# A bias table expanded from DRAM to DRAM, and the first attention loads on two queues, in a hybrid encoder kernel

## The diff under test

In the feature stage the extended table `ext` is stored as it is, six rows of 768 values, to a DRAM scratch `rel_ext`. The expansion by query is then a DMA from that scratch to `bias_rows`, with the same overlapping rows; GpSimd waits for the small store, and for the expansion only at its end. In the attention the loads of a tile are two functions; for tile 0, ScalarE's queue issues both query loads and the rows of v, ahead of the bias, and SyncE's queue the four loads of keys. For later tiles SyncE issues all seven, as before.

```diff
@@ project_features, gpsimd
-                by_query = bass.AP(ext[:].tensor, ext[:].offset + P - 1, [list(ext[:].ap[0]), [-1, P], [1, WIN]])
-                pool.dma_start(d["bias_rows"], by_query).then_inc(ext_stored, 16)
+                pool.dma_start(d["rel_ext"], ext[:]).then_inc(ext_stored, 16)
                 pool.wait_ge(ext_stored, 16)
+                by_query = bass.AP(d["rel_ext"].tensor, P - 1, [[WIN + P, HEADS], [-1, P], [1, WIN]])
+                pool.dma_start(d["bias_rows"], by_query).then_inc(bias_stored, 16)
...
                 step(NG - 2, 0, NG // 2 - 1)
+                pool.wait_ge(bias_stored, 16)
@@ attention
+        def load_queries(eng, b, p):
+
+            done = smp_loaded if b.smp else loaded[p]
+            cols = tile_rows(b.t)
+            for part, at in (("qk_hi", 0), ("qk_lo", HD)):
+                dst = q_smp[at:at + HD, :, :] if b.smp else q[at:at + HD, p, :, :]
+                eng.dma_start(dst.bitcast(F32), by_head[part][:, 0:HEADS, cols]).then_inc(done, 16)
+            blk = slice(b.t, b.t + 1) if isinstance(b.t, int) else bass.ds(b.t, 1)
+            eng.dma_start(v[:b.nq, blk, :], d["v_rows"][cols, :].rearrange("(a p) w -> p a w", a=1)).then_inc(done, 16)
+
+        def load_keys(eng, b, p):
+            done = smp_loaded if b.smp else loaded[p]
+            cols = tile_rows(b.t)
+            for part, k_part in (("qk_hi", k_hi), ("qk_lo", k_lo)):
+                for at in (0, HD):
+                    eng.dma_start(k_part[at:at + HD, :, cols].bitcast(F32), by_head[part][:, HEADS:, cols]).then_inc(done, 16)
...
@@ attention, sync
                 def load(b, p):
...
-                load(Band(0), 0)
+                    load_queries(sp, b, p)
+                    load_keys(sp, b, p)
+
+                load_keys(sp, Band(0), 0)
@@ attention, scalar
+                load_queries(act, Band(0), 0)
                 act.dma_start(bias[:], d["bias_rows"].rearrange("h p c -> p h c")).then_inc(bias_loaded, 16)
```

More of the change, by code:

```diff
@@ L427, in project_features @@
         state_stored = m.sem("state_stored")
-        table_loaded, ext_done, ext_stored = m.sem("table_loaded"), m.sem("ext_done"), m.sem("ext_stored")
+        table_loaded, ext_done, ext_stored, bias_stored = m.sem("table_loaded"), m.sem("ext_done"), m.sem("ext_stored"), m.sem("bias_stored")
         def width(g):
@@ L863, in tile_count @@
             return each * (b.t // 2 + ahead) if isinstance(b.t, int) else each // 2 * (b.t - p) + each * ahead
+        by_head = {name: d[name].rearrange("(h f) c -> f h c", f=HD) for name in ("qk_hi", "qk_lo")}
+        def load_queries(eng, b, p):
[12 more added lines that the diff above has]
+                    eng.dma_start(k_part[at:at + HD, :, cols].bitcast(F32), by_head[part][:, HEADS:, cols]).then_inc(done, 16)
         with nc.Block() as block:
@@ L867, in _ @@
             def _(sp):
-                by_head = {name: d[name].rearrange("(h f) c -> f h c", f=HD) for name in ("qk_hi", "qk_lo")}
                 def load(b, p):
[L873 to L883, removed]
-                load(Band(0), 0)
+                    load_queries(sp, b, p)
+                    load_keys(sp, b, p)
+                load_keys(sp, Band(0), 0)
                 def step(before, cur, after, p):
```

## The computation

```python
def rel_bias_lookup(table, rel):
    idx = jnp.clip(rel, A_REL_MIN, A_REL_MAX) - A_REL_MIN
    return table[:, idx].astype(jnp.float32)

# band_attention_prompt: 64 queries against 576 keys
s = jnp.einsum('bcqhd,bckhd->bchqk', qc, kb).astype(jnp.float32) * ATT_SCALE
rel = jnp.arange(CHUNK)[:, None] + A_PAST_ROWS - jnp.arange(A_BAND)[None, :]
s = s + rel_bias_lookup(table, rel)[None, None]
s = jnp.where(valid[None, :, None, None, :], s, -jnp.inf)
p = jax.nn.softmax(s, axis=-1).astype(vb.dtype)
o = jnp.einsum('bchqk,bckhd->bcqhd', p, vb)
```

## The kernel as it stood

| | us |
|---|---|
| median of 3 runs | 2827.87 |
| lowest, highest | 2824.92, 2832.82 |
| profiled execution | 2825.89 |
| its span | 2824.4 |
| TensorE busy in it | 2564.3 (91%) |
| VectorE busy | 1637.9 (58%) |
| ScalarE busy | 1056.2 (37%) |
| GpSimd busy | 166.9 (6%) |

### Profiler output for the unedited kernel

How to read it: one execution, slowest core, us unless ns; L and a number is a source line. 1 busy time by engine, 2 the same in 40 slices (tenths; PEclk the granted TensorE clock), 3 DMA queues, 4 the chain that set the end, 5 groups by cost and what they waited for, 6 DMA issues and landing times. The chain is left out here.

```text
span 2824.4 us, 47012 instructions
## 1 busy us (share of the span) xinstructions
PE 2564.3 (91%) x15072; PEld 2355.3 (83%) x15072; DVE 1637.9 (58%) x3297; ACT 1056.2 (37%) x1997; POOL 166.9 (6%) x245
## 2 busy tenths in 40 slices
PE   6999469995999787995999999999999979999998
PEld 5888469995998775884899989999999968888885
DVE  5342236444777676665899986667766654333333
ACT  4543222222665113232455554445555542111110
POOL 0000100001000570110000000000000000000000
PEclk9999779997999898997999999999999989999999
DMA  5443533226543645444777779887788744322321
GB/s 198 141 151 118 164 107 103 84 72 153 126 113 72 178 140 196 155 162 154 259 244 244 243 249 291 258 259 250 238 260 256 248 164 144 93 78 78 93 78 51
DMA packets 411909, 470.47 MB, mean 167 GB/s; under 512 B 37968, under 2 KB 345154, under 8 KB 411794
## 3 DMA queue, kind: packets, MB, share of 16 engines
q1 hardware_dynamic: 396578, 416.47, 47.8%
q0 software_dynamic: 14448, 50.77, 5.8%
q10 hardware_dynamic: 784, 1.97, 0.2%
HBM read 312.51 MB, written 157.55 MB: 166 GB/s over the span
## 5 line engine op out<-in xcount | busy, mean ns | idle before, releaser
L2289 PE MATMUL fu_ps_a<-fu_x_hi,fu_w 128*128 128x354 f32 (+1 forms) x1056 | 348.2, 330 | 46.0 <-ACT fu_part L2066 16.7
L2291 PE MATMUL fu_ps_a<-fu_x_hi,fu_w 128*128 128x354 f32 (+1 forms) x1056 | 346.6, 328 | 0.0
L2290 PE MATMUL fu_ps_a<-fu_x_lo,fu_w 128*128 128x354 f32 (+1 forms) x1056 | 346.0, 328 | 0.0
L107 PE MATMUL fd_ps_y<-fd_w_hi,fd_h_hi 128*128 128x512 f32 (+1 forms) x748 | 293.0, 392 | 17.0 <-DVE fd_h_lo L2478 17.0
L108 PE MATMUL fd_ps_y<-fd_w_lo,fd_h_hi 128*128 128x512 f32 (+1 forms) x748 | 292.4, 391 | 0.0
L109 PE MATMUL fd_ps_y<-fd_w_hi,fd_h_lo 128*128 128x512 f32 (+1 forms) x748 | 292.0, 390 | 0.0
L107 PE MATMUL pf_ps_y<-pf_xt_hi,pf_w_hi 128*128 128x304 f32 (+1 forms) x728 | 222.8, 306 | 48.4 <-ACT pf_qk_hi L571 46.2
L2478 DVE TENSOR_TENSOR fd_h_lo<-fd_h_raw,fd_h_hi 128x256 fp32r<-128x256 f32 (+1 forms) x187 | 77.7, 416 | 312.3 <-ACT fd_h_hi L2450 312.2
L2289 PEld LDWEIGHTS fu_ps_a<-fu_x_hi,fu_w 128*128 128x128 f32 x1056 | 201.1, 190 | 54.2 <-ACT fu_part L2066 17.7
L2450 ACT CAST fd_h_hi<-fd_h_raw 128x256 fp32r<-128x256 f32 (+1 forms) x187 | 74.9, 401 | 405.5 <-PE fd_ps_y L109 398.7
L109 PE MATMUL pf_ps_y<-pf_xt_hi,pf_w_lo 128*128 128x304 f32 (+1 forms) x728 | 222.0, 305 | 0.0
(11 more groups left out here) (322 smaller groups left out, 5776.0 us busy)
## 6 DMA issues: line engine op xcount, KB each, us to landing
fu_w<-fu_w_split SPq DMA_DIRECT2D x176, 512.0 KB, 4.5
fu_w_raw<-ffn_w_in SPq DMA_DIRECT2D x132, 512.0 KB, 5.7
fu_w_split<-fu_w SPq DMA_DIRECT2D x44, 1024.0 KB, 4.6
fd_h_raw<-h_t SPq DMA_DIRECT2D x176, 128.0 KB, 2.1
h_t<-fu_val SPq DMA_DIRECT2D x88, 176.0 KB, 1.9
fd_raw<-ffn_w_out SPq DMA_DIRECT2D x22, 512.0 KB, 4.7
x_rows<-pr_xr SPq DMA_DIRECT2D x16, 512.0 KB, 2.8
xt<-pr_xt SPq DMA_DIRECT2D x16, 512.0 KB, 4.0
```

The source lines that it names most:

```text
L107: pe.matmul(out, lhs_hi, rhs_hi, start=first, stop=False)
L2289: pe.matmul(out, wh, xh, start=first and k == 0, stop=False, skip_group_check=True)
L2290: pe.matmul(out, wh, xl, start=False, stop=False, skip_group_check=True)
L2291: last = pe.matmul(out, wl, xh, start=False, stop=k == KH - 1, skip_group_check=True)
```

## Measured

New time over old: 0.9829, so faster.

| | before | after |
|---|---|---|
| median, us | 2830.06 (4 runs) | 2780.96 (4 runs) |
| lowest, highest | 2824.92, 2832.82 | 2776.24, 2785.73 |
| span of the profiled execution | 2824.4 | 2782.3 |

After/before is 0.9829, with a 95% interval of 0.9803 to 0.9854: the kernel became 41 to 56 us faster.

The account below looks back on a forecast made before the run. The prediction took stores, not arithmetic, to bound the feature projection where the change acts. Its terms, 46 - 12 + 3 = 37 us gained, with 0 for the attention, gave 2791 us, range 2780 to 2808.

Parts of the forecast that it names:

- ScalarE's wait during the store: Feature stage: ScalarE cannot evacuate the next product until the stores of the two ahead land, 65.5 us.
- about six engines of sixteen: Feature stage, old store of the bias rows: DMA engines 0.40 busy at 63 GB/s while little else moves.
- 10 to 25 us for the copy: Feature stage: time of the DRAM to DRAM copy, depending on engines sharing it; the same 1,920 KB loaded in 9.5 us.
- about 12 us of the wait of 46.2 us: Feature stage: TensorE's remaining wait, as first evacuations still need storing and some stores queue behind the copy.
- some 8 us later than the old store: Feature stage: the copy's later start, which puts it after most of the first stores.
- The clock: Feature stage: TensorE resumes at half clock after standing still; avoiding this gains about 3 us.
- the new queues: Attention's first loads: same bytes in another order, queries earlier, bias about 2 us later; 0, within 4 us either way.
- GpSimd's wait: Feature stage: GpSimd waits 58.4 us for the old store and no longer waits for the expansion; no separate gain counted.

## Afterwards

### Why the prediction was right, and where its sizes were off

**The main cause.** The old store of the bias rows read six adjacent partitions of SBUF and held GpSimd for 58.4 us. Beside it the stores of queries and keys, which share the DMA engines with it, landed late: the low parts after 20.6 us (median of six, longest 34.8 us), in the same stretch after the change after 2.3 us. ScalarE could not reuse its two buffers, and TensorE, whose banks were not emptied, waited 46.2 us. With the expansion read from DRAM the copy lands 18.6 us after its issue (the old store 59.5 us), TensorE waits 6.8 us, and the feature stage is 40.7 us shorter in the profiled executions. With this part of the change alone the kernel took 2785.06 us, against 2780.96 us with all of it and 2829.48 us without. The prediction gave ScalarE's wait during the store as 65.5 us; four waits of 58.5 us in sum fall there, the rest comes later, which changes nothing in its sum.

**Why the old store was slow.** The prediction took it to run on about six engines of sixteen, and estimated 10 to 25 us for the copy, depending on how many engines share it. The number of engines is not what made it slow. With the six rows of the table moved to partitions 0, 4, 8, 12, 16 and 20, and the store otherwise the same, GpSimd waited 18.6 us for it in place of 58.4 us, and the kernel took 2793.48 us. In a stretch with about the same DMA share as under the old store (0.39 and 0.40, some six engines of sixteen) 156 GB/s moved in place of 63, other stores included. The kernel before had shown it in its trace, if one looks at the DMA share (second last column) while the store runs:

```profile
328.00:356.00 28.00, 0.94 (x7) 0.69 (x6) 0.47 (x1) 0.42 (x1) 0.04 (x1) 0.56 0.45 73
356.00:364.00 8.00, 0.00 (x0) 0.00 (x0) 0.00 (x0) 0.42 (x1) 0.00 (x0) 0.50 0.29 39
364.00:386.00 22.00, 11.46 (x46) 11.21 (x47) 0.95 (x2) 0.42 (x1) 0.00 (x0) 0.58 0.29 51
```

The share falls from 0.45 to 0.29 half way through, about two engines and a half of sixteen. That is what is left if four partitions share one way out of SBUF and two another: the two are done when the four are half done. Four rows of 128 x 2,560 = 327,680 bytes in 58.4 us are 22.4 GB/s for one such way. A row with a way of its own took 18.6 us, 17.6 GB/s, so there something else ended it first. The copy's 18.6 us lie within the estimate, but what set them is not shown.

The Trainium skill, page "SBUF — State Buffer", section "Door 1: The DMA port swizzle", puts partitions 0 to 3 on one DMA port and 4 to 7 on another, with 27.2 GB/s for each port. By that rule the rows four apart lie on six ports, and the old ones on two; the traces agree with the grouping (58.4 us against 18.6 us, and the share that falls half way), and the 22.4 GB/s, beside other stores, stay below the page's figure.

**What TensorE still waits.** The prediction kept about 12 us of the wait of 46.2 us; 6.8 us were left. The copy was expected to start some 8 us later than the old store, after most of the first stores; it was issued at 330.27 us against 326.95 us, 3.3 us later, with two pairs of stores out and two more to go by 333.73 us. The delay was less than half as long as expected and the wait smaller all the same: this term was mis-sized by 5 us, on the safe side.

**The clock.** 3 us were counted for it. TensorE's busy time over the stage went from 311.17 to 309.63 us, so it gave 1.5 us, half of that. The granted clock was 0.50 from 340 to 360 us, where TensorE stood still, and is 0.83 there now.

**The attention.** The prediction counted 0 for the new queues, and that is what came: 272.85 us before, 272.9 us after, and 272.2 us with the bias part alone. The DMA engines are busy throughout this start (a share of 0.99 in the first 40 us before), and the order of issue only moved the waits. In these 40 us TensorE waited 29.8 us for loads before; after the change it waited 27.1 us for loads (19.2 to 17.6 us for the first scores) and 3.5 us for what hangs on the bias, which lands after 13.9 us in place of 9.5 us: 30.6 us in all.

**GpSimd's wait.** The prediction named it and gave it no price. That was right: in the feature stage before, TensorE never waited for the columns that GpSimd loaded late. With the old store put back but without the wait the kernel took 2828.95 us, a ratio of 1.0002 (0.9988 to 1.0015), and TensorE waited 54.2 us; the columns, issued 57 us earlier, landed only 2.4 us earlier beside that store.

**The sum.** 37 us were forecast; with the measured terms the same sum is 46.2 - 6.8 + 1.5 = 40.9 us, so two errors of size cancel in part. The feature stage gave 40.7 us, the spans of the two profiled executions differ by 42.1 us and the medians by 49.1 us. The 7 us between the last two are within the spread of single runs (2776.24 to 2785.73 us after the change), and no stage shows them. The median of 2780.96 us lies 10 us below the 2791 us forecast and 1 us above the low end of the range: the mechanism held, but that the range still held the time is in part luck.

Whether the copy from DRAM to DRAM itself runs on six engines or on more stays open: a kernel with the queries in place of the heads as its outermost dimension, which was to tell, gave no time. The Trainium skill, page "DMA: Bandwidth & Descriptors", section "Why a DMA increments its semaphore by 16 and not by 1", says that the number of engines is the largest up to 16 that divides the outermost dimension of both sides; here that dimension is six on both, which makes six engines, an estimate by that page. In the last microseconds of the copy the DMA share (second last column) is 0.38, six of sixteen, which agrees but does not show it, as other transfers run at the same time:

```profile
345.00:348.00 3.00, 3.00 (x17) 3.00 (x16) 0.47 (x1) 1.82 (x2) 0.00 (x0) 0.68 0.38 156
```

### What to carry to other kernels

A DMA that reads a few neighbouring partitions can be several times slower than the same bytes read from partitions further apart (here 58.4 against 18.6 us), and it is not only its own waiter that pays: in this kernel the stores of another queue took 20 us and more in place of 2 us, and a wait for an evacuation on TensorE led back to it. Spread such rows over partitions four apart, or stage them through DRAM; here either brought the transfer to about 20 us. Moving loads between queues where the DMA engines were already busy all the time changed here which wait comes last, and not the time.

### What the hardware showed that was not expected

Six rows, each read out as 327,680 bytes, left SBUF in 58.4 us from adjacent partitions and in 18.6 us from partitions four apart (GpSimd's wait), a factor of 3.1, with the same bytes and the same kind of store. The copy from DRAM to DRAM, which reads the six rows 128 times with an overlap, landed 18.6 us after its issue, where the store from the spread rows landed after 19.7 us.
